# Filler products in the passages between the stages of a two-block transformer kernel

## What was changed

All fillers of the passages go, with the two waits for X that stood between them. The gate row and the transposes stay, with their own waits. Fillers elsewhere (start of the kernel, router) stay.

```diff
             def passage(n):
 
-                at = psA[:, 0, :] if n == 2 else None
-                idle(2, P, at)
                 if n < 6:
                     gate_row(n)
-                pe.wait_ge(x_ready, 2 * n + 1)
-                idle(7, P, at)
-                pe.wait_ge(x_ready, 2 * n + 2)
-                idle(4, P, at)
                 turn_x(n, 0)
                 turn_x(n, 1)
-                idle(2, P)
```

## The computation

```python
def modulated_sublayer(x, mod, g_pre, g_post, fn, weight):
    shift, scale, gate = mod[:, 0], mod[:, 1], mod[:, 2]
    h = rmsnorm(x, g_pre) * (1.0 + scale) + shift
    y = rmsnorm(fn(h), g_post)
    return x + weight * (1.0 + gate) * y

# first block, layer 0: swiglu, pool_mixer, swiglu; layer 1: swiglu, mla_mixer, swiglu
# second block: x = x + hybrid_mixer(rms_norm(x)); x = x + hier_moe(rms_norm(x))
```

## Baseline

| what | value |
|---|---|
| time, median of 3 | 1869.38 us (1868.81 to 1871.59) |
| the profiled execution's own time | 1870.97 us |
| its span | 1869.2 us |
| PE (TensorE matmul) busy | 1785.1 us, 96% |
| DVE (VectorE) busy | 956.7 us, 51% |
| ACT (ScalarE) busy | 694.6 us, 37% |
| chain that ended last | PE 78%, DMA 8%, DVE 6%, ACT 3%, issue 2% |
| share of L569 (the transposes) in that chain | 1% |
| HBM read | 481.29 MB |

### One profiled run, no edit

How to read it: one execution, slowest core, us unless ns; L and a number is a source line. 1 busy time by engine, 2 the same in 40 slices (tenths; PEclk the granted TensorE clock), 3 DMA queues, 4 the chain that set the end, 5 groups by cost and what they waited for, 6 DMA issues and landing times.

```text
span 1869.2 us, 28737 instructions
## 1 busy us (share of the span) xinstructions
PE 1785.1 (96%) x11667; PEld 1395.7 (75%) x11667; DVE 956.7 (51%) x1363; ACT 694.6 (37%) x1067; POOL 21.4 (1%) x14
## 2 busy tenths in 40 slices
PE   7999999999999998999999999999999999899998
PEld 4999988999899986579997899888864444343433
DVE  2988658887784545454545876367631111111111
ACT  3444464444544445444445633456511011010101
POOL 0000000000000000000000111000000000000000
PEclk8999999999999999999999999999999999999999
DMA  9999718997485431255452322442469999999995
GB/s 389 411 366 347 273 68 310 345 351 282 163 338 196 175 124 68 102 203 186 185 184 87 136 102 102 186 153 102 170 241 400 426 425 425 424 426 426 425 425 207
DMA packets 45315, 483.79 MB, mean 259 GB/s; under 512 B 5024, under 2 KB 5152, under 8 KB 6048
## 3 DMA queue, kind: packets, MB, share of 16 engines
q1 hardware_dynamic: 44928, 480.79, 65.1%
q10 hardware_dynamic: 288, 1.57, 0.2%
HBM read 481.29 MB, written 1.05 MB: 258 GB/s over the span
## 4 chain that ended last, share of the span: by engine, by line
PE 78%; DMA 8%; DVE 6%; ACT 3%; issue 2%; DVEq 0%; SPq 0%; ACTq 0%
PE psG L470 45%; PE psA L470 21%; PE psS L470 10%; DMA mem<-stream 8%; ACT H L1617 1%; DVE mem L2554 1%; PE psA L569 1%; DVE mem L2248 0%; PE psS L1411 0%; DVE X L2257 0%; DVE parts L2204 0%; PE psG L847 0%; DVE mem L2133 0%; DVE mem L2803 0%; DVE st L2473 0%
## 5 line engine op out<-in xcount | busy, mean ns | idle before, releaser
L470 PE MATMUL psG<-parts 128*128 128x256 f32 x6016 | 765.1, 286 | 12.5 <-DVE parts L2204 3.7
L470 PEld LDWEIGHTS psG<-parts 128*128 128x128 f32 x6016 | 743.9, 193 | 36.5 <-issue 18.5
L470 PE MATMUL psA<-parts 128*128 128x512 f32 x1184 | 295.3, 398 | 9.5 <-DVE parts L2364 7.9
L470 PEld LDWEIGHTS psA<-parts 128*128 128x128 f32 x1184 | 218.2, 191 | 68.0 <-issue 23.5
L2142 DVE TENSOR_TENSOR parts<-ring,parts 128x2048 fp32r<-128x2048 f32 x80 | 183.1, 2288 | 110.4 <-ACT parts L1583 110.4
L470 PE MATMUL psG<-mem 128*128 128x128 f32 (+4 forms) x1104 | 183.1, 430 | 1.8 <-DVE hparts L2831 1.1
L1583 ACT ACTIVATE parts<-ring 128x2048 fp32r<-128x2048 f32 x80 | 153.0, 1912 | 83.6 <-PE psA L470 83.4
L470 PEld LDWEIGHTS psG<-mem 128*64 128x64 f32 (+2 forms) x1104 | 98.6, 162 | 70.7 <-issue 65.2
L2133 DVE SCALAR_TENSOR_TENSOR mem<-ring,silc,mem 128x1536 f32<-128x1536 f32 (+1 forms) x98 | 138.8, 1417 | 2.5
L470 PE MATMUL psS<-mem 128*64 128x512 f32 (+3 forms) x580 | 119.5, 531 | 14.5 <-DMA mem<-stream 13.8
L470 PE MATMUL psS<-ring,mem 128*64 128x512 f32 (+1 forms) x584 | 130.4, 593 | 3.1 <-issue 2.2
(11 more groups left out here) (376 smaller groups left out, 1444.1 us busy)
## 6 DMA issues: line engine op xcount, KB each, us to landing
ring<-stream SPq DMA_DIRECT2D x223, 1536.0 KB, 8.3
mem<-stream SPq DMA_DIRECT2D x80, 1536.0 KB, 20.1
X<-x_in SPq DMA_DIRECT2D x1, 1024.0 KB, 17.4
ring<-stream SPq DMA_DIRECT2D x1, 1024.0 KB, 21.8
mem<-masks ACTq DMA_DIRECT2D x1, 1024.0 KB, 4.8
x_out<-X SPq DMA_DIRECT2D x4, 256.0 KB, 2.8
ring<-stream SPq DMA_DIRECT2D x1, 512.0 KB, 23.4
mem<-gain_in ACTq DMA_DIRECT2D x1, 512.0 KB, 4.6
```

The costliest lines, as they stand in the source:

```text
L470: return nc.tensor.matmul(out, lhsT, rhs, start=start, stop=stop, skip_group_check=True)
```

## Timing with the edit

The kernel needs nearly the same time, 0.23% more.

The changed kernel takes 1872.79 us (median of 10 executions, 1871.58 to 1877.38), the kernel before, measured beside it, 1869.24 us (10 executions, 1867.51 to 1871.59). The ratio is 1.0023 with a 95% interval of 1.0015 to 1.0032: 3.55 us slower. The profiled execution is the quickest of the ten (1871.58 us); three of the ten took 1875.66 to 1877.38 us, and their mean granted clock was 0.979, against 0.982 to 0.984 in the other seven.

The account below looks back on a forecast made before the run. The prediction took TensorE to bound the stages, and the chain of VectorE and ScalarE the passages. Six clock falls of 1.5 us, 9 us, less 1 us saved, made 8 us more: 1877 us, range 1870.5 to 1887 us.

Parts of the forecast that it names:

- the fillers cost almost nothing on the path: In the passages, the second tile's transposes wait 0.91 us for VectorE after the fillers, so removing fillers frees almost nothing.
- The saving of about 1 us: Removing fillers saves 0.1 to 0.2 us in each of seven passages, about 1 us in all.
- the clock would fall in six more passages: In all passages but passage 2 the clock falls and stays low through the transposes and into the next stage.
- it fell in passage 2 already: Passage 2 shows a clock of 0.83 already with its fillers, so it has little more to lose.
- The idle time in passage 1: Without fillers TensorE idles from about 244.1 to about 247.5 us, 3.4 us, and again before the second tile.
- each of the six would cost about 1.5 us: The fallen clock costs about 1.5 us in each of six passages, 9 us in sum.
- the feed-forwards don't give it back: The feed-forwards, being bound by TensorE, don't return the roughly 1.5 us lost in each of six passages.
- The way it could have ended on the other side: Clock recovers while TensorE waits for VectorE; only transposes run at half speed, time stays 1869 us; within 0.2%: chance 0.20.

## Review

### Why the prediction was right in direction and too high

**The cause.** Without its fillers TensorE stands idle in each passage while VectorE and ScalarE work through the norms, and the chip drops its granted clock to half. With the waits alone put back and no fillers the kernel took 1877.33 us against 1870.12; with only the groups of 7 and 4 fillers put back, and their waits, 1869.66 us. So it is the filler products that hold the clock, and the 3.55 us by which the changed kernel is slower (1872.79 against 1869.24 us) are the price of its fall, less what the fillers themselves had cost. More than half of the loss is paid in passages 1 and 4, by the traces. The two levels are half and full speed, as the Trainium skill has them (TensorE: Matmul & The Clock Gate, What's actually happening: 1.2 and 2.4 GHz); the rows agree, with 1.97 us for 8 transposes at a granted clock of 0.5 and 1.09 us at 1.00.

**That the fillers cost almost nothing on the path: right for passages 1, 4 and 5, wrong for the others.** In passage 1 the second tile's transposes wait for VectorE either way (0.91 us before, 1.18 us after), and the prediction took this passage for all seven. In passages 2, 3, 6 and 7 the transposes stood right behind the fillers, with no wait for VectorE between them; without fillers they came 1.3, 1.7, 1.7 and 0.6 us earlier against the products ahead. The saving of about 1 us that the prediction counted, for the outer four fillers of each passage, could not be seen: without these four, and with the clock held, the ratio to the kernel before was 0.9999 (0.9990 to 1.0008).

**That the clock would fall in six more passages, and that it fell in passage 2 already: right for the changed kernel, wrong for the kernel before.** The idle time in passage 1 was forecast as 3.4 us and came out at 3.47 us, and in the changed kernel the clock fell in all seven passages. But before the change it had fallen not only in passage 2 but around passages 3 (mean 0.91) and 6 (0.94) as well, so only four passages lost it newly. Over the seven passages the clock was at half for 37.6 us instead of 10.4 us.

**That each of the six would cost about 1.5 us, and that the feed-forwards don't give it back: this term was mis-sized.** The price depends on what runs under the low clock, and on what the kernel before had paid already. Behind passage 1 stands the pool mixer, whose first 16 products wait for nothing in either trace: 5.80 us instead of 3.69, and 2.57 us lost. Behind passage 4 it is latent attention: 1.29 us, and 0.6 us more at its next wait. Passage 5 cost 0.57 us: its transposes ran at half speed, and the clock was back for the products behind them (16 in 2.14 us, before and after); in two other kernels without its fillers the low clock lasted into these products, and it cost 1.15 and 1.9 us. Passages 2, 3 and 6 cost 0.0, 0.36 and 0.1 us: there the fillers had run partly at half speed (22 filler halves in 4.28, 4.14 and 4.10 us, against 2.72 in passage 1) and delayed the transposes, and the slow transposes cost about what the missing fillers gave back. Passage 7 cost 0.2 us. That the kernel before paid for its own falls shows in traces of kernels that kept the groups of 7 and 4 there and in which the clock happened to stay up: passage 2 took 0.83 us less than before, passage 6 1.1 us less.

Taking the fillers out of passages 1 and 4 alone cost 2.48 us, out of the other five 1.70 us. The added 27.2 us at half speed would be 13.6 us of work if products stood dense in all of it; the passages lost 5.1 us. The Trainium skill (TensorE: Matmul & The Clock Gate, Terms) reckons the penalty as about the throttled time times the missing share of the clock, which gives those 13.6 us as an estimate; here the measurement is below half of that.

**From 5.1 us in the passages to 3.55 us at the end.** In the profiled pair about 4 us returned, at the starts of feed-forwards 1 and 2 and in the hybrid mixer, and this pair ended only 0.6 us apart; the 3.55 us are the medians of ten executions each, so the sum over the passages doesn't derive them. What returned isn't slack at the two starts: a delay of 4.4 us in passages 1 and 4 with the clock held made the kernel 4.59 us slower (2.6 to 6.0 by its interval), and the two starts returned 0.2 and 0.0 us of it. TensorE waits 3.82 us (feed-forward 1) and 2.46 us (feed-forward 2) for VectorE there in both kernels. At the first start both lose clock, and how much of it lies on dense products depends on the moment: 12 products of 2.91 us took 5.46 us before and 4.58 us after. At the second the kernel before lost clock (0.89 from 500 to 515 us) and the changed one, in this execution, did not (1.00). This execution was the quickest of ten; in the three longest, up to 1877.38 us, the mean clock was lower by 0.003 to 0.005. What decides the moment was not tried.

**The way it could have ended on the other side** (only transposes at half speed, within existing waits, and no loss) came half true: in passages 2, 5 and 7, and nearly in 3 and 6, the low clock fell on the transposes alone. But it was not waits that evened it out in 2, 3, 6 and 7; it was the time that the fillers had taken. In passages 1 and 4 the low clock lasted into the next stage's products.

### What to carry to other kernels

Before a filler on an idle TensorE is taken out, read the granted clock with it, in every gap by itself, and then what stands behind the gap: the price of a fallen clock is the work on the path that runs until it comes back, not the idle time. Where the clock fell in spite of the fillers (passages 2, 3 and 6), taking them out cost 0.7 us at most in any trace, since they had delayed the transposes. Where they held it and the next stage starts dense, some 2.4 us of products in the gap (11 fillers of 0.22 us) bought back about 2 us in each of two passages, at no cost that the time shows. The waits that place the fillers in the gap are worth nothing by themselves.

### What the runs showed of the hardware

The fall comes late and outlasts the gap: after 3.47 us of idle time the first eight transposes still ran at full speed (1.09 us), the next eight 2.3 us later did not (1.97 us), and the stretch from 251 to 256 us, with TensorE busy in all of it, was at half throughout. Shorter waits can do it too: behind one of 2.46 us, at the start of feed-forward 2 before the change, 12 products took 4.58 us instead of 2.91; in the changed kernel the same wait stood there and the clock stayed at 1.00. Fillers don't always hold it: in the kernel before it stayed up where TensorE waited 0.48 to 0.79 us ahead of the group of 7 (passages 1, 4 and 5) and fell where it waited 1.93 to 2.58 us (2, 3 and 6), though in other executions with the same groups it stayed up in passage 2 or 6 too. And the cost of one fall is not a constant of the kernel: passage 5, without fillers, cost 0.57, 1.15 and 1.9 us in three traces.
